# Sixty V tiles as three rounded products, and forty more row gathers ahead of the V stage

### Which function is being tuned?

```python
def peer_block(xb, w_q, subkeys, u_tab, v_tab):
    ...
    top, pos = lax.top_k(cand, PEER_TOPK)
    eidx = jnp.take_along_axis(cidx, pos, axis=-1)
    g = jax.nn.softmax(top, axis=-1)
    u = u_tab[eidx]
    act = jax.nn.gelu(jnp.einsum('nd,nhkd->nhk', xb, u).astype(jnp.float32), approximate=False) * g
    return jnp.einsum('nhk,nhkd->nd', act.astype(xb.dtype), v_tab[eidx])
```

### What was edited?

- In the V stage, 60 of the 128 tiles (those from 33 to 123 that are no multiple of 3) are no longer one float32 product but three products of rounded operands (float32r): high x high, low x high, high x low. ScalarE rounds the tile and its coefficients (`round_tile`), VectorE subtracts to get the low parts (`low_tile`), and TensorE waits for those. Two buffers hold high parts; the low part overwrites the tile.
- `TOGETHER` goes from 188 to 228 dots; 64 instead of 24 adds are left until after the last dot.
- Gathers for dots in the U stage also wait until so many tiles are used (`tiles_ahead`).
- The four choices of blocks 1 and 2 begin after 110 dots instead of 128, and the one-hot placing after 176 instead of 148; ScalarE's order follows.
- LN2's rows load later, into other buffers.

```diff
-TOGETHER = H * K + 60
-LAST_ADDS = 24
+TOGETHER = H * K + 100
+LAST_ADDS = 64
...
-PICKS_AT = 11
+V_HIGH = 2
+SPLIT_TILES = tuple(t for t in range(33, KEYS - 4) if t % 3)
+GATE_AT = 3
+PICKS_AT = {6: H, 12: H + 1}
...
-DOTS_TO_CHOICE = 128
-DOTS_WITH_CHOICE = 2
+DOTS_TO_CHOICE = 110
+DOTS_WITH_CHOICE = (116, 122, 128, 132)
...
-DOTS_BEFORE_HOT = DOTS_TO_CHOICE + 20
+DOTS_BEFORE_HOT = H * K + 48
...
+def tiles_ahead(i):
+
+    first, placed = DOTS_WITH_CHOICE[-1], dots_at_token(1, P - 1)
+    if first < i < DOTS_BEFORE_HOT:
+        return (i - first) * HOT_AT[0] // (DOTS_BEFORE_HOT - first)
+    if placed <= i < TOGETHER:
+        start = HOT_AT[1] + P // HOT_PER_TILE
+        return start + (i - placed) * (TILES - start) // (TOGETHER - placed)
+    return 0
...
+def split_upto(i, lead):
+
+    return split_beside(i - TOGETHER + 1 + adds_after(i), lead)
+
+
+def split_beside(done, lead):
+
+    n = done * TILES // (PLACES * K - TOGETHER + H * K) + lead
+    return sum(t <= n for t in SPLIT_TILES)
...
+                if tiles_ahead(i) > 0:
+                    pool.wait_ge(tile_used, tiles_ahead(i))
...
+            def round_tile(k):
+
+                t = SPLIT_TILES[k]
+                at, c = TILES + t, t // A_CHUNK
+                act.wait_ge(tile_loaded[at % RING], (at // RING) * 16 + 16)
+                if k < V_HIGH:
+                    act.wait_ge(tile_used, TILES + 2 * ROW // P)
+                else:
+                    act.wait_ge(tile_used, TILES + SPLIT_TILES[k - V_HIGH] + 1)
+                act.activation(v_high[k % V_HIGH], tile[at % RING], ACT.Copy).then_inc(v_high_ready, 1)
+                act.wait_ge(a_loaded[c % A_SLOTS], (c // A_SLOTS) * 16 + 16)
+                act.wait_ge(s_gated, c + 1)
+                for b, coefs in enumerate(dense_coefs(t)):
+                    act.activation(split_coefs[:, k % V_HIGH, 0, b, :], coefs, ACT.Copy).then_inc(v_high_ready, 1)
...
+            for i in range(TOGETHER, PLACES * K):
+                c = i - TOGETHER + A_SLOTS
+                if c < TILES // A_CHUNK:
+                    load_dense(c)
+                activate_upto(i - 1)
+                for k in range(rounds, split_upto(i, 2)):
+                    round_tile(k)
+                rounds = split_upto(i, 2)
...
-                        mm = pe.matmul(bank[4 * b + j][:, :], coefs[b], tile[at % RING][:, j * 512:(j + 1) * 512],
-                                       start=(t == 0), stop=(t == TILES - 1), skip_group_check=True)
+                        cols = slice(j * 512, (j + 1) * 512)
+                        out = bank[4 * b + j][:, :]
+                        if t in SPLIT_TILES:
+                            high, low = v_high[k % V_HIGH][:, cols], v_low[at % RING][:, cols]
+                            split = split_coefs[:, k % V_HIGH, :, b, :]
+                            pe.matmul(out, split[:, 0, :], high, start=False, stop=False, skip_group_check=True)
+                            pe.matmul(out, split[:, 1, :], high, start=False, stop=False, skip_group_check=True)
+                            mm = pe.matmul(out, split[:, 0, :], low, start=False, stop=False, skip_group_check=True)
...
+            def low_tile(k):
+
+                t = SPLIT_TILES[k]
+                dve.wait_ge(v_high_ready, 3 * k + 3)
+                slot = (TILES + t) % RING
+                for b, coefs in enumerate(dense_coefs(t)):
+                    dve.tensor_tensor(split_coefs[:, k % V_HIGH, 1, b, :], coefs, split_coefs[:, k % V_HIGH, 0, b, :],
+                                      ALU.subtract)
+                dve.tensor_tensor(v_low[slot], tile[slot], v_high[k % V_HIGH], ALU.subtract).then_inc(v_low_ready, 1)
...
+                for k in range(split, split_upto(i, 1)):
+                    low_tile(k)
+                split = split_upto(i, 1)
                 for j in range(added, adds_after(i)):
                     add_row(j)
                 added = adds_after(i)
```

More of the change, by code:

```diff
@@ L178, in sem @@
             return ctx.enter_context(nc.semaphore(name))
+        SCRATCH = 9728
         with ExitStack() as rounded:
-            arena_r, x1_r, ln_rows_r = (
+            arena_r, x1_r, ln_rows_r, cache_r, scratch_r = (
                 rounded.enter_context(nc.sbuf_tensor(name, shape, F32R))
                 for name, shape in (("arena_rounded", [P, 12 * ROW]), ("x_high", [P, NB * D]),
-                                    ("w_high", [P, 4, UNIT])))
+                                    ("w_high", [P, 4, UNIT]), ("cache_rounded", [P, 4 * UNIT]),
+                                    ("scratch_rounded", [P, SCRATCH])))
         arena = sb("arena", [P, 12, ROW])
@@ L233, in build @@
         key_scores = [[old_keys, after[0], after[1], old_keys], after[2:6]]
-        SCRATCH = 9728
         scratch = sb("scratch", [P, SCRATCH])
@@ L311, in build @@
         a_slot, s_slot = chunks[:, 0:A_SLOTS], chunks[:, A_SLOTS:2 * A_SLOTS]
-        ln2_rows = arena[:, 0:2, :]
+        ln2_rows = arena[:, 2:4, :]
+        v_low = [ln_rows_r[:, 0:2, :].rearrange("p a n -> p (a n)"), ln_rows_r[:, 2:4, :].rearrange("p a n -> p (a n)"),
+                 cache_r[:, 0:ROW], cache_r[:, ROW:2 * ROW]]
+        v_high = [arena_r[:, i * ROW:(i + 1) * ROW] for i in range(V_HIGH)]
+        split_coefs = scratch_r[:, 2 * ROW:2 * ROW + 2 * V_HIGH * DENSE * P]\
+            .rearrange("p (s x b n) -> p s x b n", s=V_HIGH, x=2, b=DENSE)
         tile = [ln_rows[:, 0, :], ln_rows[:, 1, :], cache[:, 0:2, :].rearrange("p a n -> p (a n)"),
@@ L426, in build @@
             sem, ("picks_turned", "picks_copied", "hot_ready", "hot_used", "a_copied", "a_spilled", "tile_used"))
+        v_high_ready, v_low_ready = sem("v_high_ready"), sem("v_low_ready")
         residual2_ready, dense_added, dense0_done = sem("residual2_ready"), sem("dense_added"), sem("dense0_done")
@@ L453, in build, with dense_coefs @@
         POOL_CONSTS = 36
+        def dense_coefs(t):
+            own = by_expert[0][:, t, :] if t < LOW_KEYS else by_expert[1][:, t - LOW_KEYS, :]
+            return a_slot[:, t // A_CHUNK % A_SLOTS, t % A_CHUNK, :], own
         def x1_chunk(b, n):
@@ L662, in _ @@
                     load_a(c + 1)
-                if t == 40:
+                if t == 72:
                     sp.dma_start(ln2_rows, ln2).then_inc(ln_loaded, 16)
@@ L1168, in _ @@
             queries(1)
+            gate_numerators(1, 0)
+            queries(2)
+            gate_numerators(1, 1)
+            queries(3)
             activate(7)
[L1170 to L1179, removed]
+            gate_numerators(1, 2)
+            for c in range(HOT_AT[0] // A_CHUNK):
+                if c == GATE_AT:
+                    gate_numerators(1, 3)
+                if c in PICKS_AT:
+                    activate(PICKS_AT[c])
+                activate_dense(c)
             act.wait_ge(gates_ready[1], 4)
@@ L1182, in _ @@
                 load_dense(c)
-            active = [H + 1]
+            active = [H + len(PICKS_AT)]
             def activate_upto(n):
@@ L1188, in activate_upto @@
                     active[0] += 1
+            activate_upto(DOTS_BEFORE_HOT)
             for t in range(HOT_AT[0], TILES):
@@ L1211, in _ @@
             act.activation(residual2, x1[:, 2, :], ACT.Copy, scale=ALPHA).then_inc(residual2_ready, 1)
-            for c in range(A_SLOTS, TILES // A_CHUNK):
+            def round_tile(k):
[11 more added lines that the diff above has]
+                    act.activation(split_coefs[:, k % V_HIGH, 0, b, :], coefs, ACT.Copy).then_inc(v_high_ready, 1)
+            rounds = 0
+            for i in range(TOGETHER, PLACES * K):
[6 more added lines that the diff above has]
+                rounds = split_upto(i, 2)
+            for c in range(PLACES * K - TOGETHER + A_SLOTS, TILES // A_CHUNK):
                 load_dense(c)
-                activate_upto(TOGETHER + c - 2 * A_SLOTS + 1)
             activate_upto(PLACES * K)
+            for k in range(rounds, len(SPLIT_TILES)):
+                round_tile(k)
             for n, b in enumerate(LN2_ORDER):
@@ L1639, in use_tile @@
                     pe.wait_ge(s_gated, c + 1)
-                own = by_expert[0][:, t, :] if t < LOW_KEYS else by_expert[1][:, t - LOW_KEYS, :]
-                coefs = (a_slot[:, c % A_SLOTS, t % A_CHUNK, :], own)
+                coefs = dense_coefs(t)
+                if t in SPLIT_TILES:
+                    k = SPLIT_TILES.index(t)
+                    pe.wait_ge(v_low_ready, k + 1)
                 for b in blocks:
                     for j in range(4):
-                        mm = pe.matmul(bank[4 * b + j][:, :], coefs[b], tile[at % RING][:, j * 512:(j + 1) * 512],
-                                       start=(t == 0), stop=(t == TILES - 1), skip_group_check=True)
+                        cols = slice(j * 512, (j + 1) * 512)
+                        out = bank[4 * b + j][:, :]
+                        if t in SPLIT_TILES:
```

(17 more changed lines are left out.)

### Where does the old version spend its time?

The page is one execution under the profiler, slowest core; times in us unless marked ns, Lnnn a source line. Parts: engine busy times, 40 slices in busy tenths (PEclk is TensorE's granted clock), DMA queues, the critical chain, the costliest instruction groups (busy, mean ns, idle before and its releaser), DMA issues.

```text
span 2519.0 us, 27989 instructions
## 1 busy us (share of the span) xinstructions
PE 2376.4 (94%) x11450; PEld 1689.5 (67%) x11450; DVE 1471.4 (58%) x2390; ACT 415.2 (16%) x734; POOL 624.4 (25%) x464
## 2 busy tenths in 40 slices
PE   7999999999989989898899699999999999999994
PEld 6997488888874478898899699744444444444442
DVE  6673342768677777585139495165545555555556
ACT  5775011122222020110014032000000000000001
POOL 2000001332333330112001211144334344444320
PEclk9999999999999989999999899999999999999997
DMA  9996865999999987899999999999999999999992
GB/s 372 324 327 254 338 240 203 368 395 366 382 353 408 416 355 292 326 357 413 383 325 369 407 399 359 331 414 419 418 418 409 396 411 417 415 414 418 375 421 110
DMA packets 153151, 914.23 MB, mean 363 GB/s; under 512 B 15936, under 2 KB 18112, under 8 KB 53440
## 3 DMA queue, kind: packets, MB, share of 16 engines
q1 hardware_dynamic: 87456, 482.51, 49.5%
q0 software_dynamic: 56064, 404.78, 39.8%
q10 hardware_dynamic: 9504, 25.17, 2.6%
HBM read 886.18 MB, written 26.21 MB: 362 GB/s over the span
## 4 chain that ended last, share of the span: by engine, by line
PE 72%; DMA 17%; DVE 7%; issue 2%; ACT 1%; POOL 1%; SPq 0%; DVEq 0%; POOLq 0%
PE bank L1644 34%; PE bank L1621 15%; PE bank L1453 7%; DMA cache<-u_tiles 6%; DMA scratch<-peer_u,idx_u 4%; DMA arena<-peer_u,idx_u 4%; PE bank L1426 3%; PE bank L1604 3%; DMA arena<-w_out 2%; DVE scratch L1982 1%; DVE arena L1982 1%; PE bank L1309 1%; PE bank L1235 1%; PE bank L1294 1%; PE bank L1384 1%
## 5 line engine op out<-in xcount | busy, mean ns | idle before, releaser
L1982 DVE CUSTOM_DVE_ANT_0 arena<-arena,x 128x2048 f32<-128x2048 f32 x207 | 471.9, 2287 | 142.0 <-DMA arena<-peer_u,idx_u 141.8
L2040 DVE SCALAR_TENSOR_TENSOR scratch<-scratch,gate 128x2048 f32<-128x2048 f32 x112 | 263.3, 2350 | 361.3 <-DMA scratch<-peer_v,idx_v 361.1
L770 POOL DMA_INDIRECT arena<-peer_u,idx_u x207 | 287.5, 1389 | 639.8 <-DVE dots L1982 587.8
L785 POOL DMA_INDIRECT scratch<-peer_v,idx_v x112 | 223.3, 1994 | 440.5 <-DVE scratch L2040 427.4
L1621 PE MATMUL bank<-scratch,cache 128*128 128x128 f32 x2048 | 239.7, 277 | 32.8 <-DMA cache<-u_tiles 32.7
L1621 PEld LDWEIGHTS bank<-scratch,cache 128*128 128x128 f32 x2048 | 234.3, 193 | 35.7 <-DMA cache<-u_tiles 35.7
L1621 PE MATMUL bank<-scratch,ln_rows 128*128 128x128 f32 x2048 | 237.4, 276 | 15.0 <-DMA ln_rows<-u_tiles 13.1
L1621 PEld LDWEIGHTS bank<-scratch,ln_rows 128*128 128x128 f32 x2048 | 232.3, 192 | 17.3 <-DMA ln_rows<-u_tiles 15.2
L1644 PE MATMUL bank<-ln_rows,scratch 128*128 128x512 f32 x512 | 230.1, 592 | 0.7 <-ACT scratch L1112 0.7
L1644 PE MATMUL bank<-cache,scratch 128*128 128x512 f32 x512 | 230.0, 592 | 0.0
L1644 PE MATMUL bank<-cache,arena 128*128 128x512 f32 x512 | 230.0, 592 | 0.0
(11 more groups left out here) (246 smaller groups left out, 2773.2 us busy)
## 6 DMA issues: line engine op xcount, KB each, us to landing
arena<-w_heads SPq DMA_DIRECT2D x96, 1024.0 KB, 9.2
ln_rows<-u_tiles SPq DMA_DIRECT2D x64, 1024.0 KB, 8.3
cache<-u_tiles SPq DMA_DIRECT2D x64, 1024.0 KB, 7.8
ln_rows<-peer_v SPq DMA_DIRECT2D x64, 1024.0 KB, 9.3
cache<-peer_v SPq DMA_DIRECT2D x64, 1024.0 KB, 9.1
arena<-w_out SPq DMA_DIRECT2D x26, 1024.0 KB, 9.6
arena<-w_q SPq DMA_DIRECT2D x24, 1024.0 KB, 5.1
scratch<-w_q SPq DMA_DIRECT2D x8, 1024.0 KB, 9.1
```

Source lines behind the costliest of these rows:

```text
L770: pool.indirect_dma_start(out=u_row[slot], out_offset=None, in_=peer_u, in_offset=bass.IndirectOffsetOnAxis(ap=idx_u[:, p % 2, k:k + 1], a ...
L785: pool.indirect_dma_start(out=v_row[slot], out_offset=None, in_=peer_v, in_offset=bass.IndirectOffsetOnAxis(ap=idx_v[:, q % 2, k:k + 1], a ...
L1982: dve.tensor_tensor_reduce(u_row[slot], u_row[slot], x1[:, 0 if p < H else 2, :], 1.0, 0.0, ALU.mult, ALU.add, dots[:, p % 2, k:k + 1]).th ...
L2040: dve.scalar_tensor_tensor(out=residual2, in0=v_row[slot], scalar=coef[:, GROUPS_DENSE + q, k:k + 1], in1=residual2, op0=ALU.mult, op1=ALU ...
```

### How long did it take before?

| | us |
|---|---|
| time, median of 3 runs | 2521.44 (2519.41 to 2524.14) |
| the profiled execution's own time | 2520.74 |
| its span in the profile | 2519.0 |
| TensorE busy | 2376.4 (94%) |
| VectorE busy | 1471.4 (58%) |
| ScalarE busy | 415.2 (16%) |
| GpSimd busy | 624.4 (25%) |
| DMA, mean over the span | 363 GB/s, 914.23 MB |

### What was expected?

The V stage was taken to set the end, TensorE finishing closely after the also full DMA engines. Terms: -81 saved + 15 stalls + 22 waits for U tiles = -44 us, giving 2477 us, range 2440 to 2510.

### Did it help?

The kernel now needs 1.9% more time.

| | before | after |
|---|---|---|
| time, median of 4 runs | 2520.43 us | 2569.06 us (2565.41 to 2573.02) |
| ratio | 1 | 1.0192, 95% interval 1.0171 to 1.0212 |
| span in the profile | 2519.0 us | 2571.3 us |
| first U product starts | 1020.79 us | 1029.69 us |
| first V product starts | 1606.05 us | 1676.60 us |

The account below looks back on a forecast made before the run.

Parts of the forecast that it names:

- TensorE's saving: V stage: three rounded products take 0.69 us against 0.859, saving 1.35 us a tile, 81 us on 60 tiles.
- the floor of the V stage: V stage: the least time TensorE needs once 60 tiles are split, about 790 us.
- The bytes of the V stage: V stage: 40 gathers, 42 MB, leave it; the remaining 310 MB at 404 GB/s need 767 us.
- the room for 42 MB in the U stage: U stage: its spare DMA room is about as large as the moved gathers need, but not all usable while tiles load.
- the holes: U stage: low DMA rates, 239 GB/s at its start and 314 near 1,275 us, which block 2's gathers would fill.
- 22 us of waits for U tiles: U stage: charge for moving 42 MB of gathers into it, 22 us added to the time.
- 15 us of stalls: V stage: charge for engines handing on split tiles in order and VectorE awaiting gathered rows; the stage gains about 66 us.
- the way to the other side: V and U stages: TensorE waits 2 us on most split tiles, U stage grows 40 us, about 2545 us; slower 0.09.

### Why was the prediction wrong?

**The outcome and its main cause.** The change made the kernel 49 us slower (ratio 1.0192, 1.0171 to 1.0212); the forecast was 44 us faster. The main cause is the U stage. The 40 gathers of 1 MB that now come ahead of the V stage, with the choices that make room for them, made the U stage 62 us longer (646.9 us instead of 585.3), and the V stage started at 1676.6 us instead of 1606.05. With every other part of the change but no split tile the kernel took 2587.6 us, 67 us more than before, and its U stage 649.8 us. Against this the split tiles gave back only 18 us.

The V stage's later start is 71 us in all. Nine of them lie ahead of the U stage, which began at 1029.7 us instead of 1020.8. In runs with the same code up to there it began anywhere from 1016.7 to 1029.7 us, so these nine are not shown to come from the change.

**TensorE's saving was right.** The forecast took 1.35 us a split tile from the pace of rounded products in the first projection, 81 us in all, and put the floor of the V stage at about 790 us (its own numbers, 865 less 81, give 784). Three tiles, one plain and two split, take 17.76 us where nothing waits, so a split tile takes 5.44 us against 6.87: 1.43 us saved, 85 us in all. With four buffers for gathered V rows instead of two, and the loads of kept U activations issued earlier, the stage ran in 798.8 us, 67 us less than before. The bytes of the V stage came out as forecast, too: 313 MB against 310, and from 1912 to 2240 us the DMA engines were only 0.87 busy. The Trainium skill (FP8 and Floating Point Precision, TensorE Precision Notes) says that true FP32 takes four passes through the array. The trace agrees roughly: 0.859 us for a float32 product of 512 columns, 0.23 us for a rounded one, a ratio of 3.7.

**The step that failed first: the room for 42 MB in the U stage.** The forecast held that the room there was about as large as the need, that earlier choices would let the gathers fill the holes, and charged 22 us of waits for U tiles. The U stage grew by 62 us. Waits for U tiles rose by 32 us. Two waits that the forecast did not list made up 15 us, one for the one-hot masks (7.7 us) and one just ahead of the first V product (7.9 us instead of 0.7). The other 15 us were TensorE's own products taking longer, at a mean granted clock of 0.98 instead of 0.99.

The room was not there. The U stage of the kernel before already moved 376 GB/s for 585 us. In the kernel after, the DMA engines move 418 GB/s where they are full (from 1050 to 1350 us). The difference over 585 us is room for 25 MB, an estimate, and 42 MB had to go in. The filled hole from 1250 to 1300 us (314 to 420 GB/s) shows how little a hole holds: from 1050 to 1350 us the rate rose from 372 to 418 GB/s, which is 14 MB in 300 us. The U stage now moves 402 GB/s for 647 us, 260 MB instead of 220. At 418 GB/s 260 MB would need 622 us, so some 37 of the 62 us are bytes that can't fit, an estimate, and the rest is time in which the engines were not full, such as 1550 to 1600 us at 279 GB/s.

Earlier choices did not remove the hole that they make. From 950 to 1050 us VectorE, which makes the choices, is busy 96 of 100 us, and the hole that lay at 1000 to 1050 us (239 GB/s) now lies at 900 to 1000 us (262 and 272 GB/s).

The suspects in this stage were parted in part. Earlier choices alone cost 7 us (2532.8 against 2525.75). Without the pacing of gathers (their wait for used tiles) the V stage starts at 1679.2 us and the time is 2573.75 us, so pacing is not it. That leaves about 60 us with the moved gathers and what goes with them, the share of adds and the later one-hot placing; a smaller number of gathers was not tried.

The Trainium skill (DMA: Bandwidth & Descriptors, Where 436 GB/s comes from) says that the HBM side, near 358 GB/s for a core, binds transfers between HBM and SBUF, and also names a measured 425 GB/s for 16 MB. Here 418 GB/s held for 300 us, and 120 of the 125 MB moved in them were loads from HBM; the measurement decides, and the ceiling to reckon with in this kernel is about 420.

**The second: "15 us of stalls" in the V stage.** TensorE waited 45.7 us for low parts (what is left of a tile after rounding, made by VectorE), and its products took 22 us longer than at the full clock. Together that is 68 us, and it left 18 of the 85 us. The forecast had seen the hand-over and the gathered rows, and named them as the way to the other side: 2 us on most split tiles, a U stage 40 us longer, about 2545 us. The waits came otherwise, ten in all and up to 10.8 us long.

Two waits in VectorE's order hid behind each other. While dots and adds run side by side only two V rows are under way, so VectorE stands before an add; and the loads of kept activations are issued in ScalarE's order, behind roundings that wait for tiles and for TensorE, so VectorE stands before the gating of coefficients. Every low part stands behind both. Issuing the loads earlier took their wait from 57 us to nothing and changed the time by less than could be measured (2564.15 us). Four V rows instead of two cut 20 us (2549.07 us, in four runs between 2539 and 2566). Both together cut 47 us, to 2522.4 us (ratio to before 0.9991, 0.9975 to 1.0007), with 10.4 us of waits left. Placing the split tiles earlier in VectorE's order gave nothing (2572.8 us): it made the loads later still, with one wait of 60.9 us.

**What moved gathers and splits do to each other.** Split tiles alone, with the gathers where they were, took 2541.7 us, 21 us more than before: TensorE waited 75 us, and its products took 26 us longer than at the full clock. The gathers moved (with the choices and the pacing) and no split took 67 us more, since TensorE alone already fills the V stage (867 us). That both are needed in the V stage was foreseen; that their price in the U stage, 62 us, is nearly as large as all that they gave in the V stage at best, 67 us, was not.

**Left open.** How the some 60 us of the moved gathers divide between bytes and holes was worked out from windows, not measured by a run. The later one-hot placing was not tried by itself. The profile names no cause for the idle time ahead of the first V product.

### What carries over to other kernels?

Count room for moved transfers as (full rate less present rate) times the stretch, stage by stage, and ask whether the engine that issues or consumes them is free in the holes; here a hole that VectorE's choices made moved with the choices. When an in-order engine hands a critical operand on, list everything that stands ahead of it in that order: removing one late wait may show no gain until the next is removed too, so test suspected waits together as well as alone. Add to each stall the slower products that come with it: here 22 us beside 46 us of waits. Check that a faster stage is worth more than what it cost to unload it elsewhere.

### What did the runs show of the hardware?

TensorE's granted clock fell in the stretches with stalls, and so the stalls cost about half as much again as their waits. In the kernel after, behind a wait of 1.85 us for a low part; the wait for a low part before it, 10.8 us, had ended 34 us earlier (start us, us):

```profile
2064.72 0.47 PE L1717 MATMUL bank<-arena_rounded,scratch_rounded 128*128 128x512 f32 x1 [1.85 <-DVE cache_rounded L2128]
...
2066.27 0.63 PE L1719 MATMUL bank<-cache_rounded,scratch_rounded 128*128 128x512 f32 x1
2066.69 0.63 PE L1717 MATMUL bank<-arena_rounded,scratch_rounded 128*128 128x512 f32 x1
...
2069.37 0.39 PE L1718 MATMUL bank<-arena_rounded,scratch_rounded 128*128 128x512 f32 x1
2069.60 0.39 PE L1719 MATMUL bank<-cache_rounded,scratch_rounded 128*128 128x512 f32 x1
```

Rounded products start 0.42 us apart from 2066 us on, the 1.2 GHz level, and 0.23 us apart three microseconds later, at 2.4 GHz. The granted clock was 0.92 on average from 1912 to 2240 us, and 1.00 in the V stage of the run without a split tile from 1700 us on. Over the stage it comes to 22 us: 68 plain tiles of 6.87 us and 60 split ones of 5.44 us are 793.5 us, of which the last 13.7 us (block 1's part of the last four tiles) lie behind the stage's end on the path. That leaves 780 us; TensorE was busy for 802 of the stage's 848 us, and the other 45.7 us are the waits. With four V rows and the earlier loads it waited 10.4 us and was busy for 788 us, 8 us more than at the full clock.
